# Turning the gated head outputs by DMA transposes on SyncE for 14 of 16 head units

**Profiler page.** The page is one execution under the profiler, slowest core; times in us unless marked ns, Lnnn a source line. Parts: engine busy times, 40 slices in busy tenths (PEclk is TensorE's granted clock), DMA queues, the critical chain, the costliest instruction groups (busy, mean ns, idle before and its releaser), DMA issues.

```text
span 1904.5 us, 45784 instructions; the slowest of 8 cores (1893.1 to 1904.5 us)
## 1 busy us (share of the span) xinstructions
PE 1798.1 (94%) x14248; PEld 1137.1 (60%) x14248; DVE 1284.2 (67%) x2738; ACT 1206.6 (63%) x2457; POOL 328.6 (17%) x316
## 2 busy tenths in 40 slices
PE   5557999999999999999999999999999999999999
PEld 2113445666666656575757576686786777754444
DVE  4586622578778887888887887667675556764443
ACT  3335438888988888988898766666666666720000
POOL 1571410101011110101010441101101002410000
PEclk8878999999999999999999999999999999999999
DMA  9999341313131232213130424325322115775554
GB/s 297 326 319 301 100 123 45 85 52 87 54 83 61 54 93 64 84 41 89 38 105 24 123 65 146 112 77 158 90 90 89 47 46 154 196 225 152 154 155 138
DMA packets 122797, 225.78 MB, mean 119 GB/s; under 512 B 11458, under 2 KB 69058, under 8 KB 116930
## 3 DMA queue, kind: packets, MB, share of 16 engines
q1 hardware_dynamic: 109124, 201.88, 36.7%
q10 hardware_dynamic: 13440, 20.98, 3.0%
HBM read 197.53 MB, written 25.30 MB: 117 GB/s over the span
## 4 chain that ended last, share of the span: by engine, by line
PE 81%; DMA 6%; DVE 6%; issue 3%; SPq 2%; ACT 1%; POOL 0%; DVEq 0%; ACTq 0%; POOLq 0%
PE ps L1530 23%; PE ps L1534 21%; PE ps L1511 12%; PE ps L1574 6%; PE ps L1550 6%; PE ps L1588 6%; PE ps L1429 2%; DMA RP<-w_ada_t 2%; DVE BMX L1136 2%; PE ps L1601 2%; DMA stg<-w_in_s 2%; PE ps L1540 1%; DMA M<-w_ada_g 1%; DMA RP<-xt 1%; PE ps L1479 1%
## 5 line engine op out<-in xcount | busy, mean ns | idle before, releaser
L1530 PE MATMUL ps<-W,hT 128*128 128x256 bf16 x4096 | 524.2, 272 | 0.1
L1534 PE MATMUL ps<-hT,W 128*128 128x512 bf16 x2048 | 521.3, 380 | 3.0 <-DVE RP L1272 2.6
L1020 ACT ACTIVATE P<-ps,small 128x512 bf16<-128x512 f32 (+3 forms) x640 | 388.3, 621 | 121.9 <-PE ps L1550 119.4
L1530 PEld LDWEIGHTS ps<-W,hT 128*128 128x128 bf16 x4096 | 383.9, 98 | 56.6 <-issue 7.2
L775 POOL CAST W<-stg 128x1024 bf16<-128x1024 f32 x128 | 137.4, 1095 | 1019.8 <-PE ps L1530 498.1
L1321 DVE TENSOR_TENSOR P<-P,mask 128x512 bf16<-128x512 bf16 (+1 forms) x320 | 207.1, 662 | 152.4 <-ACT P L1020 151.2
L1354 DVE TENSOR_SCALAR_CACHE_REDUCE M<-RI,small 128x384 uint8<-128x384 f32 (+7 forms) x196 | 282.7, 1474 | 0.6
L1534 PEld LDWEIGHTS ps<-hT,W 128*128 128x128 bf16 x2048 | 185.3, 98 | 163.0 <-issue 13.3
L1574 PE MATMUL ps<-RP,P 128*128 128x129 bf16 x2176 | 226.8, 220 | 11.4 <-DVE yt L1334 3.6
L1066 ACT ACTIVATE RI<-ps 128x512 bf16<-128x512 f32 (+3 forms) x404 | 204.6, 539 | 28.1 <-PE ps L1588 25.4
L1550 PE MATMUL ps<-RP 128*128 128x128 bf16 x2176 | 221.1, 219 | 1.2 <-ACT P L1020 0.3
(11 more groups left out here) (143 smaller groups left out, 2009.4 us busy)
## 6 DMA issues: line engine op xcount, KB each, us to landing
stg<-w_in_s SPq DMA_DIRECT2D x136, 512.0 KB, 5.1
RP<-w_ada_t SPq DMA_DIRECT2D x32, 1024.0 KB, 9.8
M<-w_ada_g SPq DMA_DIRECT2D x64, 256.0 KB, 3.6
BMX<-x SPq DMA_DIRECT2D x42, 256.0 KB, 4.0
out<-sd ACTq DMA_DIRECT2D x42, 256.0 KB, 4.0
RI<-xt SPq DMA_DIRECT2D x8, 1024.0 KB, 13.2
stg<-w_out SPq DMA_DIRECT2D x16, 512.0 KB, 6.2
M<-w_out SPq DMA_DIRECT2D x16, 512.0 KB, 7.1
```

What stands on the lines that cost most here:

```text
L1020: e.activation(out=Pt[k % 4][:, 128 * b0:512], in_=PS[n % 3][:, 128 * b0:512], func=AF.Exp, bias=biasc[:, 16 * h + v:16 * h + v + 1], scal ...
L1530: ins = e.matmul(out=bank[:, 256 * (qh // 2):256 * (qh // 2 + 1)].rearrange("p (r n) -> p r n", r=2), lhsT=hT[:, dh, tb * 128:(tb + 1) * 1 ...
L1534: ins = e.matmul(out=bank, lhsT=W[r][:, dh, :], rhs=hT[:, dh, i * 512:(i + 1) * 512], start=(dh == 0), stop=(dh == 15))
```

**Starting point.**

| | us |
|---|---|
| time, median of 3 runs (lowest, highest) | 1913.45 (1908.45, 1915.84) |
| span of the profiled execution, slowest core (all cores) | 1904.5 (1893.1 to 1904.5) |
| TensorE busy in the span | 1798.1 (94%) |
| ScalarE busy | 1206.6 (63%) |
| VectorE busy | 1284.2 (67%) |
| chain that ended last, TensorE's share | 81% |
| stretch 412 to 700: TensorE busy, ScalarE busy, DMA share | 283.84, 254.71, 0.27 |
| stretch 700 to 1150: the same | 440.28, 373.74, 0.26 |
| stretch 1150 to 1560: the same | 406.91, 270.42, 0.31 |
| stretch 1560 to 1710: the same | 144.98, 86.02, 0.63 |
| six turns between 1300 and 1420, first and last start | 1307.4, 1405.3 |

**Computes.**

```python
h = _rms_norm(x, g_norm) * (1.0 + scale[:, None, :]) + shift[:, None, :]
proj = h @ w_in
qa, ka, va, za, q_idx, k_idx, w_idx, qb, kb, vb, zb = jnp.split(proj, COL_SPLITS, axis=-1)
...
ya = _dsa_attention(qa, ka, va, q_idx, k_idx, w_idx, _alibi_slopes(N_HEADS_A))
yb = _moba_attention(qb, kb, vb, _alibi_slopes(N_HEADS_B))
ya = ya.reshape(B, L, D_A) * jax.nn.silu(za)
yb = yb.reshape(B, L, D_B) * jax.nn.silu(zb)
y = jnp.concatenate([ya, yb], axis=-1) @ w_out
return x + gate[:, None, :] * y
```

**Change tried.** For p below 15 (units 0 to 13, 56 of 64 turns) the TensorE transposes and the ScalarE copies are gone. SyncE issues one DMA transpose per turn, SBUF to SBUF, from yt to yb or yTa. The turns of units 14 and 15 stay as they were. VectorE's next write into a yt buffer waits for the DMA that read it (d_yt) in place of TensorE. The store of yb to DRAM is issued by SyncE just ahead of the next turn. The loads of the last product's weights (load_wo), which stood at the start of phase 15, now follow the last DMA turn. ORDER is unchanged; the turns that left are out of the ring's numbering.

```diff
-        if _s[0] in ("S", "L", "N", "GT", "BM", "MT", "GM", "YT"):
+        if _s[0] in ("S", "L", "N", "GT", "BM", "MT", "GM") or (_s[0] == "YT" and _p >= 15):
...
+            def store_y(p, j):
+                e.wait_ge(*d_yt[j].at(p - 1))
+                e.dma_start(out=y_d[p - 1, :, j * 512:(j + 1) * 512], in_=yb[j]).then_inc(*d_ys[j].up(p - 1))
...
-                if ph == 15:
-                    for cc in range(14):
-                        load_wo(cc)
...
-                    elif s[0] == "YT" and p <= 8:
-                        e.wait_ge(*a_ring.at(RING[p, "YT", s[1]]))
-                        e.dma_start(out=y_d[p - 1, :, s[1] * 512:(s[1] + 1) * 512], in_=yb[s[1]]).then_inc(*d_ys[s[1]].up(p - 1))
+                    elif s[0] == "YT" and p < 15:
+                        j = s[1]
+                        if (p, j) > (1, 0) and (p, j) <= (9, 0):
+                            store_y(*((p, j - 1) if j else (p - 1, 3)))
+                        dst = yb[j] if p <= 8 else yTa[:, UNITS[p - 1], j * 512:(j + 1) * 512]
+                        if 2 <= p <= 8:
+                            e.wait_ge(*d_ys[j].at(p - 2))
...
+                        e.wait_ge(*v_y.at(p - 1, j, 1))
+                        e.dma_start_transpose(out=dst.rearrange("p (b t) -> p b t", b=4), in_=yt[j % 2]).then_inc(*d_yt[j].up(p - 1))
+                        if (p, j) == (14, 3):
+                            for cc in range(14):
+                                load_wo(cc)
...
# ScalarE
-                    elif s[0] == "YT":
+                    elif s[0] == "YT" and p >= 15:
...
# VectorE, ahead of a write into yt
-                        if j >= 2:
-                            e.wait_ge(*t_ring.at(RING[p, "YT", j - 2]))
-                        elif a:
-                            e.wait_ge(*t_ring.at(RING[p - 1, "YT", j + 2]))
+                        if a or j >= 2:
+                            pp, jj = (p, j - 2) if j >= 2 else (p - 1, j + 2)
+                            e.wait_ge(*(t_ring.at(RING[pp, "YT", jj]) if pp >= 15 else d_yt[jj].at(pp - 1)))
...
# TensorE, the last product
+                    e.wait_ge(*d_yt[nt // 16].at(13))
...
-                    elif s[0] == "YT":
+                    elif s[0] == "YT" and p >= 15:
```

More of the change, by code:

```diff
@@ L57, in _op @@
         return self
-    then_inc = wait_ge = matmul = transpose = activation = dma_start = memset = max = _op
+    then_inc = wait_ge = matmul = transpose = activation = dma_start = dma_start_transpose = memset = max = _op
     tensor_copy = tensor_tensor = tensor_scalar = scalar_tensor_tensor = tensor_reduce = reciprocal = affine_select = _op
@@ L484, in build_nc @@
         d_ys = [Sem("d_ys%d" % i, 16) for i in range(4)]
+        d_yt = [Sem("d_yt%d" % i, 16) for i in range(4)]
         d_yr = [Sem("d_yr%d" % c, 16) for c in range(4)]
@@ L525, in build_nc @@
         p_wo = Sem("p_wo")
-        sems = [d_const, d_c, d_cb, *d_ada, *d_x[0], *d_x[1], *d_w, *d_we, *d_qs[0], *d_qs[1], *d_qi, *d_ys, *d_yr, *d_gada, d_gb, d_mw, d_mr[2], d_mr[3], *d_wo[0], *d_wo[1], *d_xo, *d_out,
+        sems = [d_const, d_c, d_cb, *d_ada, *d_x[0], *d_x[1], *d_w, *d_we, *d_qs[0], *d_qs[1], *d_qi, *d_ys, *d_yt, *d_yr, *d_gada, d_gb, d_mw, d_mr[2], d_mr[3], *d_wo[0], *d_wo[1], *d_xo, *d_out,
                 t_mod, t_x, t_proj, t_ring, t_acc, t_pv, t_out, a_mod, a_x, a_proj, a_sq, a_ring, a_rs, a_score,
@@ L743, in sp @@
                             e.dma_start(out=keep[j].rearrange("p (n t) -> p n t", n=n), in_=src).then_inc(*d_mr[j].up(p - 1))
-                    elif s[0] == "YT" and p <= 8:
-                        e.wait_ge(*a_ring.at(RING[p, "YT", s[1]]))
-                        e.dma_start(out=y_d[p - 1, :, s[1] * 512:(s[1] + 1) * 512], in_=yb[s[1]]).then_inc(*d_ys[s[1]].up(p - 1))
+                    elif s[0] == "YT" and p < 15:
[5 more added lines that the diff above has]
+                            e.wait_ge(*d_ys[j].at(p - 2))
+                        if p == 9 and j == 0:
+                            for tb in (7, 8):
+                                e.wait_ge(*v_mask.at(tb))
+                                e.wait_ge(*t_ring.at(RING[8, "MT", tb, tb // 8]))
+                        e.wait_ge(*v_y.at(p - 1, j, 1))
[3 more added lines that the diff above has]
+                                load_wo(cc)
                     elif s[0] == "GA":
@@ L1079, in act @@
                         e.wait_ge(*t_ring.at(n))
[L1080 to L1090, removed]
+                        e.activation(out=yTa[:, UNITS[a], j * 512:(j + 1) * 512], in_=PS[n % 3][:, 0:256].bitcast(BF16), func=AF.Identity).then_inc(*a_ring.up(n))
                     elif s[0] == "GT":
```

**Effect.** Slower: a run takes 1.6% more time than it did.

The kernel with the DMA turns takes 1943.27 us (median of 5 runs) against 1913.45 us, a ratio of 1.0158 with a 95% interval of 1.0138 to 1.0178. It is slower by 1.6%, where about 15 us less was forecast. A median counts every run, and a ratio leaves out those, of which every kernel here has some, in which the cores of one die ran longer at a lower granted clock; gains and losses are read from the ratios.

The account below looks back on a forecast made before the run. TensorE was taken to bound the kernel from 412 to 1710 us. Removal gains of 12.3, some 2 and 1 us made about 15 us less; 1 us taken off for the added transposes and SyncE's stops gave 1899 us, range 1889 to 1920.

Parts of the forecast that it names:

- TensorE bounds the stretch: From 412 to 1710 us, TensorE was taken as the bound: busy 1276.0 of 1298 us, ScalarE busy 984.9.
- each turn holds its stream for 0.22 us: One turn of four transposes was read to hold TensorE's stream from 1330.33 to 1330.55, 0.22 us.
- the 15 forecast for the removal: Sum claimed for taking 56 turns off TensorE and their copies off ScalarE: about 15 us less.
- The 12.3 us of 56 turns: Gain claimed in TensorE's stream from removing 56 turns of 0.22 us each: 12.3 us.
- the extra 2 us for idle time: Idle time of TensorE ahead of the turns, 2.9 us for 64; some 2 us more claimed to go.
- 1 us for ScalarE's relief: ScalarE loses 56 copies of 0.6 us, 33 us; claimed worth 1 us on TensorE's path.
- the DMA transposes would be hidden: 56 added DMA transposes of 128 KB, claimed hidden even if several times slower than a 2.5 us store.
- mean distance of 20 us between turns: Turns about 20 us apart, from six between 1307.4 and 1405.3; a yt buffer is written again two turns later.
- The way to the other side: Transposes over 20 us stop VectorE ahead of yt, then TensorE, and queue weight loads: about 1927 us; chance of slower 0.18.
- 0.5 us a stop: In the slower case, 56 stops were priced at 0.5 us each, net of the 15 us saved.
- SyncE's stops could hold a weight load back by a few us: SyncE stops each turn until VectorE has written yt; weights are cast well ahead; with the added transposes, 1 us taken off.

**Why the prediction was wrong.**

**That TensorE bounds the stretch and each turn holds its stream for 0.22 us: right, a little too large in the sum.** With TensorE's turns gone and nothing put in their place, the kernel took 1897.7 us, 0.9943 of the kernel before (0.9923 to 0.9963), about 11 us less against the 15 forecast for the removal. Two units in which TensorE did not stop became 0.7 and 0.9 us shorter, as 4 x 0.22 us says. The units together became 7.6 us shorter in the mean of the cores. The 12.3 us of 56 turns did not come in full; TensorE's waits for VectorE to empty a PSUM bank rose from 3.6 to 8.8 us (slowest cores); the extra 2 us for idle time and 1 us for ScalarE's relief, which the forecast added, did not show.

**That the DMA transposes would be hidden: wrong, and this step turned the sign.** The forecast took a mean distance of 20 us between turns, saw that a buffer is written again two turns later, and concluded that even a transfer several times slower than a 2.5 us store would have time. The transfer was within what this allows for: it lands 5.0 to 5.8 us after its issue. The distance was the wrong one. What counts is how long before the next write into the buffer the turn is issued, and by the list of steps, which all engines follow, eight of the 56 turns stand one step ahead of that write. TensorE could be so late, with 0.62 us for two turns and VectorE's next write 1.8 us behind them. SyncE issued such a turn 69 us after its buffer was full and VectorE stood 8.24 us for it. On the slowest core there were nine waits, 33.9 us together, and 27.2 us of them were behind five of these eight turns.

The list of steps was in the source, and the trace before had the rows that show it: two turns at once at 644.76 and the write into the buffer at 647.18. The six turns from which the distance was taken lie between 1300 and 1420, in units of another pattern. The costliest waits lie in the units before 1150, and there no distance was read.

**The price of a stop: under-sized.** The way to the other side that the forecast named, VectorE stopping ahead of yt and TensorE behind it, is the one that happened, at nine places and not at 56, and without a transfer of over 20 us. It was priced at 0.5 us a stop. In the mean of the cores the 16 units took 36.5 us more than with TensorE's turns gone and nothing in their place, which is about 4 us for each of the nine stops if all of it is put down to them. TensorE's idle time in the units rose by 29.8 us against the kernel before, and a cost that was not in the sum came on top: TensorE, having stood, was granted 1.2 in place of 2.4 GHz for 44.4 us of the units, before for 5.5 us. At half speed these 38.9 us cost up to 19.4 us, fewer where TensorE stood anyway. 29.8 + 19.4 - 12.3 is 36.9 us as an upper bound, and the units grew by 28.9 us.

**The main cause of the measured outcome** is therefore the place of the DMA turns in the list, not the DMA transposes. With nine of the 56 turns issued as soon as their buffer was full, and the other 47, the transfers and the buffers unchanged, the kernel took 1904.47 us, 0.9965 of the kernel before (0.9932 to 0.9998), where the change had taken 1943.27 us, 1.0158 of it. The Trainium skill, page "DMA: Bandwidth & Descriptors", section "Rules for kernel authors", asks for a DMA to be issued early and its semaphore to be waited on late; this case agrees, with 8.24 us of standing for a turn issued at 648.65 and none for the same turn issued at 575.37.

**That SyncE's stops could hold a weight load back by a few us, at no great cost: right for the change, wrong as soon as the turns are early.** In the changed kernel TensorE waited 0.3 us for a weight cast. With all 56 turns moved to the last write of their buffer, no wait of VectorE for DMA was left, but the kernel took 1911.23 us, 1.0008 of the kernel before (0.9989 to 1.0027). SyncE ran its program in order, and having stood 7.6 us for VectorE it sent a weight load late; GpSimd stood 19.62 us for the load, and TensorE 5.6 us for a mask that GpSimd makes behind the cast. On the mean of the cores the units took 7.1 us more than with no turns, 3.7 of them in this one unit. How the other 3.4 us divide among SyncE, the traffic and the clock was not isolated.

**What to carry to other kernels.**

When a transfer takes over what an engine did in place, read the shortest distance from its issue to the next use of its buffers, place by place in the list of steps; a mean over some other stretch says nothing about it. A step may stand late in the list because it was cheap there (here 0.62 us for two turns), and a transfer of 5 us that takes it over needs another place. Issue it when its data is complete, but look at what stands behind it in the issuing engine's queue, and price a stop of the bounding engine with the clock that it loses.

**What the runs showed of the hardware.**

A DMA transpose of 128x512 bf16 from SBUF to SBUF held SyncE for 1.2 us in the median, where a plain 128 KB store held it for 0.3 to 0.4 us, and landed in 5.0 to 5.8 us in the median (2.3 to 11.8). With all turns early they landed in 3.8 to 4.1 us. The Trainium skill, page "Advanced Engine Details and Errata", section "X-Bar Transpose (TRN2)", has transposing DMAs as fast as regular ones. This case agrees for transfers issued behind others; alone, a transpose took 0.7 us longer. The landing went with what was still under way, more than with the kind of DMA. Issued while no earlier DMA of the core was in flight, a plain 128 KB store landed in 1.7 us (15 in the kernel before, median) and a transpose of the same size in 2.4 us (20 in the kernel with all turns early). With an earlier DMA in flight it was 5.2 us for the stores of the kernel before (17), 7.2 us for the 32 stores of the kernel that had no DMA transposes at all, and 4.9 to 5.5 us for the transposes. In the changed kernel every transpose was issued with another DMA in flight.

The transposes raised the packets of a core from 122797 to 153259, 544 for each, and the share of the queue from 36.7% of 1904.5 us to 41.3% of 1941.7 us, which is 103 us of all 16 engines together; put down to the transposes alone, an estimate, it is 1.8 us for each.

The half clock was the other surprise. In the unit looked at, a stretch of 40 us in which TensorE was busy 30.76 us ran at a mean granted clock of 0.83, while the stretches on both sides, busy 39.99 us each, ran at 1.00.
